# A decoder trunk of GLA, gMLP and two FFNs: half-width level products, a root on another engine, another load order

## The diff under test

The level products of blocks 64 to 1 move only the queries of odd blocks: 64 columns per head instead of 128, stored without gaps in PSUM; the copies to `att` write and read the mask at the odd blocks alone. The three operations that build `root_parts` for gMLP go from GpSimd to VectorE, behind one more cut. `xt` 3 is loaded ahead of units 4 and 5 and the masks, which go later. One cut goes from ahead of the first residual addition to behind the second, at the boundaries into FFN 0 and FFN 1.

```diff
--- before.py
+++ after.py
@@ -449,6 +449,10 @@
 
         NL = len(LEVELS)
 
+        def level_scores(n):
+
+            return ps[:, n % 2, 0:BANK // 2].rearrange("p (h m b) -> p h m b", h=HEADS, b=LEVELS[n])
+
         ATTENTION_CUTS = {5: 4, 6: 5, 7: 6, TILES: 7}
 
         MAIN = [("f0", ffn_order()), ("m", gmlp_order()), ("f1", ffn_order())]
@@ -523,16 +527,17 @@
             sp.dma_start(after[:, :], dram["after"]).then_inc(tri_ld, 16)
             load_xt(2)
             load_x(2)
+            load_xt(3)
             load_unit(4)
-            load_unit(5)
-
             sp.wait_ge(wg_lo_done, 1)
-            sp.dma_start(mask_stage[:, :, :], dram["level_masks"]).then_inc(masks_ld, 16)
-            load_xt(3)
             for i in range(3, TILES):
                 if i + 1 < TILES:
                     load_xt(i + 1)
                 load_x(i)
+                if i == 3:
+                    load_unit(5)
+                if i == 4:
+                    sp.dma_start(mask_stage[:, :, :], dram["level_masks"]).then_inc(masks_ld, 16)
                 if i in (5, 6):
                     load_unit(i + 1)
 
@@ -696,10 +701,11 @@
                 wait(pe, level_kept, n - 1)
                 for hd in range(HEADS):
                     if n < NL:
-                        a = b = zz[:, n % 2, tile(hd)]
+                        b = LEVELS[n]
+                        z = zz[:, n % 2, tile(hd)]
+                        mm = pe.matmul(level_scores(n)[:, hd, :, :], z, level(z, b)[:, :, 1, :], start=True, stop=True)
                     else:
-                        a, b = k_t[:, tile(hd)], q_t[:, tile(hd)]
-                    mm = pe.matmul(ps[:, n % 2, tile(hd)], a, b, start=True, stop=True)
+                        mm = pe.matmul(ps[:, n % 2, tile(hd)], k_t[:, tile(hd)], q_t[:, tile(hd)], start=True, stop=True)
                 mm.then_inc(level_ready, 1)
 
 
@@ -1359,8 +1365,16 @@
                 else:
                     dve.wait_ge(level_kept, n)
                 nc.vector.tensor_copy(tick[:, :], minus_half[:, 0:1])
-                nc.vector.copy_predicated(att[:, :, :], masks[:, (n + 1) % (NL + 1):(n + 1) % (NL + 1) + 1, :].to_broadcast(
-                    [P, HEADS, P]), k4(ps[:, n % 2, :])).then_inc(level_kept, 1)
+                mask = masks[:, (n + 1) % (NL + 1):(n + 1) % (NL + 1) + 1, :]
+                if n < NL:
+                    b = LEVELS[n]
+                    odd = mask.rearrange("p h (m two b) -> p h m two b", two=2, b=b)[:, :, :, 1, :]
+                    nc.vector.copy_predicated(
+                        att[:, :, :].rearrange("p h (m two b) -> p h m two b", two=2, b=b)[:, :, :, 1, :],
+                        odd.to_broadcast([P, HEADS, P // (2 * b), b]), level_scores(n)).then_inc(level_kept, 1)
+                else:
+                    nc.vector.copy_predicated(att[:, :, :], mask.to_broadcast([P, HEADS, P]), k4(ps[:, n % 2, :])
+                                              ).then_inc(level_kept, 1)
 
             def sums_lo(part):
                 for c in range(4):
@@ -1473,18 +1487,31 @@
             heads_normed(1)
             turn_lo(0, 1)
             cut_lo(dve, 15)
-            cuts(st.gla + 2)
+            cuts(st.gla + 1)
             add_residual(1, 0, st.gla)
             for phase, order in MAIN:
                 n = TURN[phase]
                 turn_lo(n, 0)
                 add_residual(n, 1, st.starts[phase])
+                cuts(st.starts[phase] + 2)
                 turn_lo(n, 1)
                 cuts(st.starts[phase] + 3)
                 norm_mean(n)
+                if phase == "m":
+                    cuts(st.starts[phase] + 4)
+                    dve.wait_ge(n_rstd, n)
+                    nc.vector.tensor_tensor(root_ms[:, :], nms[:, n - 1:n], nrstd[:, n - 1:n], ALU.mult
+                                            ).then_inc(root_made, 1)
+                    dve.wait_ge(root_made, 1)
+                    dve.wait_ge(root_zero, 1)
+                    nc.vector.tensor_copy(root_parts[:, 0:2 * ROWS], root_ms[:, 0:1].to_broadcast([P, 2 * ROWS])
+                                          ).then_inc(root_made, 1)
+                    dve.wait_ge(root_made, 2)
+                    nc.vector.tensor_tensor(root_parts[:, 2 * ROWS:3 * ROWS], root_ms[:, 0:1].to_broadcast([P, ROWS]),
+                                            f32(root_parts[:, 0:ROWS]), ALU.subtract).then_inc(root_made, 1)
                 for item, j in order:
                     if st.count(phase, item, j):
-                        cuts(min(st.end(phase, item, j) + AHEAD_LOW, st.ends[phase] + 2))
+                        cuts(min(st.end(phase, item, j) + AHEAD_LOW, st.ends[phase] + (1 if phase == "m" else 2)))
                     if item == "T":
                         panel_lo(phase, j, 4 if phase == "m" else WIDTHS[j] // P)
                     if phase != "m" and item == "u":
@@ -1598,17 +1625,6 @@
             for phase, order in MAIN:
                 n = TURN[phase]
                 norm_root(n)
-                if phase == "m":
-                    pool.wait_ge(n_rstd, n)
-                    nc.gpsimd.tensor_tensor(root_ms[:, :], nms[:, n - 1:n], nrstd[:, n - 1:n], ALU.mult
-                                            ).then_inc(root_made, 1)
-                    pool.wait_ge(root_made, 1)
-                    pool.wait_ge(root_zero, 1)
-                    nc.gpsimd.tensor_copy(root_parts[:, 0:2 * ROWS], root_ms[:, 0:1].to_broadcast([P, 2 * ROWS])
-                                          ).then_inc(root_made, 1)
-                    pool.wait_ge(root_made, 2)
-                    nc.gpsimd.tensor_tensor(root_parts[:, 2 * ROWS:3 * ROWS], root_ms[:, 0:1].to_broadcast([P, ROWS]),
-                                            f32(root_parts[:, 0:ROWS]), ALU.subtract).then_inc(root_made, 1)
                 for item, j in order:
                     if phase == "m" and (item, j) == ("v", EJ - 1):
                         pool.wait_ge(v_ms, 1)
```

## The computation

```python
D_MODEL, SEQ, DEPTH = 1024, 1024, 2            # D_FF = 2816, gMLP width 6144, GLA: 4 heads, dk 128, dv 256

def gla_mixer(h, w_in, w_gate2, b_gate, g_norm, w_out):
    proj = h @ w_in                            # q, k, v, g_out, a_lr
    ...
    log_a = jax.nn.log_sigmoid((a_lr @ w_gate2 + b_gate).astype(jnp.float32)) / GLA_TAU
    ...
    def step(state, inp):
        qc, kc, vc, lc = inp
        bcum = jnp.cumsum(lc, axis=2)
        o_inter = jnp.einsum('bhcd,bhde->bhce', qc * jnp.exp(bcum), state)
        diff = bcum[:, :, :, None, :] - bcum[:, :, None, :, :]
        decay = jnp.exp(jnp.where(causal[:, :, None], diff, -jnp.inf))
        attn = jnp.einsum('bhtd,bhsd,bhtsd->bhts', qc, kc, decay)
        o = o_inter + jnp.einsum('bhts,bhse->bhte', attn, vc)
        ...
    o = rms_norm(o, g_norm) * jax.nn.silu(g_out.reshape(B, S, H, dv))
    return o.reshape(B, S, H * dv) @ w_out

def gmlp_mixer(h, w_in, b_in, ln_g, ln_b, w_s, b_s, w_out):
    z = jax.nn.gelu(h @ w_in + b_in)
    u, v = z[..., :E], z[..., E:]
    v = layer_norm(v, ln_g, ln_b)
    ...
    return (u * sv.reshape(B, S, E)) @ w_out

def reference(x, ...):
    h = x
    for i in range(DEPTH):                     # layer 0: GLA, layer 1: gMLP
        h = h + mixer_i(rms_norm(h, norm_mix[i]))
        h = h + swiglu(rms_norm(h, norm_ffn[i]), w_ffn_gate[i], w_ffn_up[i], w_ffn_down[i])
    return rms_norm(h, norm_final)
```

## The kernel as it stood

| stretch, us | PE busy, us | VectorE busy, us | granted clock of TensorE | DMA share |
|---|---|---|---|---|
| 20 to 40 (first tiles) | 17.64 | 10.72 | 0.91 | 0.99 |
| 40 to 60 | 17.41 | 12.58 | 0.91 | 0.33 |
| 60 to 80 | 20.00 | 13.20 | 1.00 | 0.46 |
| 175 to 200 (into FFN 0) | 21.54 | 17.67 | 0.93 | 0.82 |
| 200 to 230 | 29.06 | 29.77 | 1.00 | 0.99 |
| 300 to 340 (into gMLP) | 36.66 | 34.53 | 0.96 | 1.00 |
| 380 to 420 (into FFN 1) | 38.24 | 35.63 | 1.00 | 0.92 |

### Profiler output for the unedited kernel

One profiled execution on the slowest core, in us unless ns is written; L12 is line 12 of the kernel. 1 busy time (PEld: TensorE's weight loads), 2 busy tenths in 40 slices (PEclk: granted clock), 3 DMA queues, 4 the chain that ended last, 5 costly groups with the idle time before them and its releaser, 6 DMA issues.

```text
span 512.6 us, 6077 instructions; the slowest of 8 cores (509.2 to 512.6 us)
## 1 busy us (share of the span) xinstructions
PE 478.0 (93%) x2317; PEld 392.8 (77%) x2317; DVE 402.2 (78%) x361; ACT 349.5 (68%) x368; POOL 68.0 (13%) x63
## 2 busy tenths in 40 slices
PE   0987999999999979999999979999999899999995
PEld 0766888888889848778888758878888678888883
DVE  2745877675597488999978787999999889998873
ACT  3565778655762448887877469878787389777741
POOL 0033322222500107130000060010000010000000
PEclk9989999999999989999999999999999999999999
DMA  7993443646994479999999999999999889999801
GB/s 171 306 302 141 156 174 124 215 129 230 282 314 164 160 251 256 334 340 347 341 338 339 331 343 335 331 343 340 346 332 329 288 263 331 346 330 347 293 0 41
DMA packets 22732, 136.89 MB, mean 267 GB/s; under 512 B 2704, under 2 KB 3216, under 8 KB 8112
## 3 DMA queue, kind: packets, MB, share of 16 engines
q1 hardware_dynamic: 22432, 135.76, 79.6%
q0 software_dynamic: 272, 0.75, 0.6%
HBM read 135.98 MB, written 0.52 MB: 266 GB/s over the span
## 4 chain that ended last, share of the span: by engine, by line
PE 53%; issue 20%; DVE 14%; DMA 6%; POOL 3%; ACT 2%; SPq 2%; POOLq 0%; DVEq 0%; ACTq 0%
PE ps L443 15%; PE ps L445 15%; PE ps L444 15%; DVE low L423 9%; DMA xt_raw<-xt 6%; PE ps L702 1%; SPq L502 1%; POOL nrstd L1591 1%; PE ps L745 1%; POOL xt_raw L1552 1%; PE ps L858 1%; PE ps L597 1%; PE ps L883 1%; PE ps L598 1%; DVE a_lo L1418 1%
## 5 line engine op out<-in xcount | busy, mean ns | idle before, releaser
L423 DVE TENSOR_TENSOR low<-raw,high 128x2048 fp32r<-128x2048 f32 x114 | 259.7, 2319 | 5.5 <-ACT high L418 5.5
L418 ACT ACTIVATE high<-raw 128x2048 fp32r<-128x2048 f32 x114 | 215.6, 1912 | 20.2 <-PE ps L445 20.2
L443 PE MATMUL ps<-high,a_hi 128*128 128x512 f32 (+1 forms) x352 | 138.9, 395 | 14.7 <-DVE low L436 13.0
L445 PE MATMUL ps<-high,a_lo 128*128 128x512 f32 (+1 forms) x352 | 135.6, 385 | 0.0
L444 PE MATMUL ps<-low,a_hi 128*128 128x512 f32 (+1 forms) x352 | 135.4, 385 | 0.0
L443 PEld LDWEIGHTS ps<-high,a_hi 128*128 128x128 f32 x352 | 67.3, 191 | 29.9 <-DVE low L436 13.4
L445 PEld LDWEIGHTS ps<-high,a_lo 128*128 128x128 f32 x352 | 67.1, 191 | 13.5
L444 PEld LDWEIGHTS ps<-low,a_hi 128*128 128x128 f32 x352 | 67.4, 191 | 12.2
L443 PE MATMUL ps<-high,ht_hi 128*128 128x512 f32 x136 | 54.6, 402 | 0.6 <-DVE ht_lo L1467 0.6
L445 PE MATMUL ps<-high,ht_lo 128*128 128x512 f32 x136 | 53.9, 396 | 0.0
L444 PE MATMUL ps<-low,ht_hi 128*128 128x512 f32 x136 | 53.8, 396 | 0.0
(11 more groups left out here) (184 smaller groups left out, 611.3 us busy)
## 6 DMA issues: line engine op xcount, KB each, us to landing
raw<-w SPq DMA_DIRECT2D x114, 1024.0 KB, 10.4
raw<-w SPq DMA_DIRECT2D x8, 512.0 KB, 9.7
xt_raw<-xt SPq DMA_DIRECT2D x7, 512.0 KB, 7.7
xr<-x SPq DMA_DIRECT2D x7, 512.0 KB, 4.4
xr<-x SPq DMA_DIRECT2D x7, 256.0 KB, 5.9
xt_raw<-xt SPq DMA_DIRECT2D x2, 256.0 KB, 7.2
h<-x SPq DMA_DIRECT2D x1, 512.0 KB, 16.1
mask_stage<-level_masks SPq DMA_DIRECT2D x1, 512.0 KB, 16.0
```

Of the source, the lines that this page charges most:

```text
L418: nc.scalar.activation(w_hi(u), w_raw(u), ACT.Copy).then_inc(hi_done, 1)
L423: nc.vector.tensor_tensor(w_lo(u), w_raw(u), f32(w_hi(u)), ALU.subtract).then_inc(lo_done, 1)
L443: pe.matmul(out, s_hi, m_hi, start=first, stop=False)
L445: return pe.matmul(out, s_lo, m_hi, start=False, stop=last)
```

## A guess before measuring

TensorE, nearly always busy from 60 us on, was taken as the bound: 2 + 3.5 + 3 + 1.5 = 10 us, less about 1 for waits on cuts, gave 505.0 us, between 500.5 and 510.5.

## On the chip

The edit saved 1.4% of the run time.

The changed kernel took 506.90 us, median of 4 runs (506.46 to 507.28), beside 513.93 us for the kernel before: a ratio of 0.9864, 95% interval [0.9847, 0.9881], 7.0 us less. The span of the slowest core went from 512.6 to 504.0 us. In some executions the cores of one die hold a lower granted clock and the time is longer (527.85 us once for the kernel before, 551.46 us once for the one with two cuts ahead of the first residual addition): the ratios leave these out, and in the set of runs of the last two experiments every execution was of this kind, so their times bear no verdict, and their traces are read on core 0, whose granted clock was 1.00 in the stretches shown.

A forecast was written before the change was run, and what follows sets the result against it.

The forecast's parts named there:

- Level products: GLA levels on TensorE: seven of eight move half the columns, 3.1 us if columns count, little if weight loads pace; took 2.
- Load order: Fourth transposed tile lands some 10 us sooner; TensorE's 2.6 us wait goes, the clock dip gives about 1 more: 3.5 us.
- Root: Ahead of gMLP: on VectorE the three operations end before TensorE is ready, removing its 3.3 us wait; took 3 us.
- The feared delay of VectorE's cuts: Part of the worst case: doubly strided small-block copies and the root on VectorE delay cuts by 2 us more.
- Residual additions: At two of three boundaries one cut of about 2.3 us goes behind the first addition; of 3.7 us waits, took 1.5.
- What comes back: Over the whole kernel, about 1 us of the 10 us gain returns as waits on cuts.
- The rival that did not come: In the FFN, TensorE 10 us ahead meets weights not landed, loses all; cuts 2 us later: 516 us, no separate chance.

The follow-up runs named there:

- the last two experiments: The kernel before with only the narrow level products and masked copies, 556.47 us; the changed kernel with 64 stationary columns in its level products too, 551.61 us.

## Looking back

### Why the total was near and the terms were not

The time forecast was 505.0 us, measured were 506.9: 7.0 us gained where 9 were forecast. The direction, the waits that would go or shrink, and the bound by TensorE were right; every term of the sum was off. That their errors made up for each other in part is luck.

**Main cause.** The gain is TensorE's idle time and the slow clock behind it, taken away at three places, and next to none of it is the half-width levels. With the root put back on GpSimd the gain shrank by 3.6 us (ratio 0.9935 against 0.9864); with two weight cuts ahead of the residual again by 2.2 us (0.9907); with the old load order by 2.0 us (0.9902); with full-width levels and copies by 0.2 us (0.9868, no difference that the intervals can tell). These add up to 8.0 against the 7.0 of the whole; each is uncertain by more than 1 us either way. Run side by side, the first three took 3.7, 2.0 and 1.5 us more than the kernel with full-width levels.

The profiles of the slowest cores say the same in another way. TensorE's waits, the one for the first weights included, fell from 27.9 to 24.3 us. The mean granted clock rose from 0.985 of 512.6 us to 0.993 of 504.0 us: an estimate of (1 - 0.985) x 512.6 = 7.7 us lost to the clock before and 3.5 after. These 3.6 and 4.2 us are 7.8 of the 8.6 us by which the span shrank.

**Level products: forecast 2 us, measured 0.1 to 0.2.** The prediction said that seven levels would give 3.1 us if time goes by columns and little if the weight loads set the pace, and took 2. This choice between two prices is what failed: halving the moving columns left the pace nearly as it was. A level of four heads is eight passes, each with a load of its own. With 128 moving and 128 stationary columns it takes 0.89 us and the product behind it 0.23; with 64 moving columns 0.84 and 0.28, the same 1.12 us together. With 64 stationary columns too (a kernel that leaves out half of the scores) the level takes 0.61 us, and 0.068 us a pass when two levels stand back to back, against 0.108 (1.73 us for 16) with 128; the recorded loads took 138 ns instead of 192. So with 64 moving columns it is the stationary side that sets the pace, and halving the moving side alone had bought 0.003 us a pass (0.111 to 0.108). Whether 64 stationary columns would help without the narrow moving side was not run. The Trainium skill, in "TensorE: Matmul & The Clock Gate", section "LDWEIGHTS (loading the stationary operand)", has the time of a load go by its columns, columns/1.2 ns: an estimate of 107 ns for 128 columns and 53 for 64. The 0.108 us a pass at 128 stationary columns agrees; the 0.068 us at 64 is above it. The masked copies fell from 0.73 to about 0.44 us each on VectorE, and this gave nothing, since TensorE was busy for 22.00 of 22 us there before and after.

**Load order: forecast 3.5 us, measured 2.0.** The forecast was that the fourth transposed tile lands sooner when it is asked for ahead of two weight units and the masks, and that TensorE's wait and the slow clock behind it go. The mechanism was right on the slowest core: its tile took 15.49 us to land, TensorE idled 2.6 us, and the next four full-width products took 0.41 to 0.53 us until the clock was back. The load was issued no earlier after the change (29.39 us against 29.30); it only had less in front of it, and GpSimd began on the tile at 39.70 us instead of 44.86. With the old order restored the wait returned whole, on three of eight cores. The error was to read one core for all. Before, the stretch from tile 1 to the last tile took 60.5 us on one core and 64.8 on another; now it takes 60.5 to 61.3 on each. That is the 3.5 us of the forecast, for the slowest core alone. The new order takes away the lateness of the late cores only, and other things also decide which core ends last.

**Root: forecast 3 us, measured 3.6.** The forecast was the 3.3 us that TensorE waits for GpSimd's last operation, less a little. The three operations took 1.75, 2.19 and 2.16 us on GpSimd and take 0.16, 0.19 and 0.19 us on VectorE. The transpose no longer waits 3.3 us. What the forecast left out is the clock: in the kernel before, the products behind the wait took 0.43 us each instead of 0.23, seven of them, which is 7 x 0.2 = 1.4 us. The pieces of that chain (start us, us, what):

```profile
303.49 2.17 POOL root_parts L1610
...
305.70 0.47 PE ps L842
306.18 0.43 PE ps L443
...
308.74 0.43 PE ps L443
309.16 0.25 PE ps L444
```

From 305.70 to 309.20 us the granted clock was 0.52: 0.43 against 0.23 us is the lower of the clock's two levels, 1.2 GHz, against 2.4. In the changed kernel TensorE runs into this transpose without a wait, and the products ahead of it take 0.23 us. Part of these 3.3 + 1.4 = 4.7 us comes back a little later: the wait for ScalarE's `ln_g` grew from 0.6 to 1.8 us, which leaves 3.5. The feared delay of VectorE's cuts did not show there: the waits for weight cuts are 2.5 us with the root on either engine, as one cut fits into the 2.5 us in which GpSimd takes the root.

**Residual additions: forecast 1.5 us, measured 2.2 by the times and 1.7 to 2.2 by the starts over all cores, counted from the end of attention.** The forecast was that a cut moved behind the first addition takes part of TensorE's wait for it away, at two boundaries. A cut of 2.2 us no longer stands ahead of the addition into FFN 0; the addition begins 4.35 us earlier than before, of which 2.2 had been gained up to the end of attention. The clock belongs here too. Before the change, the products behind that wait (start us, us, what):

```profile
188.10 0.61 DVE h L1426
...
189.98 0.43 PE ps L445
```

And in the changed kernel:

```profile
178.03 2.21 DVE low L423
...
180.28 0.50 PE ps L443
180.78 0.23 PE ps L444
```

The granted clock of this stretch of 25 us went from 0.93 to 1.00 on the slowest core, an estimate of 0.07 x 25 = 1.75 us. Against it, TensorE's waits for cuts grew: those of L423 from 0.8 to 2.5 us over the run, those for `a_lo` from 0.8 to 1.7. VectorE has the same cuts to make, so an addition that is moved ahead leaves others behind. With both cuts ahead again, the waits for `h` were 3.0 us and those for the cuts 2.3 us less, so the waits alone give 0.7 us; the rest of the 2.2 fits the estimate for the clock, which no run took apart. At the boundary into FFN 1 the wait for `h` of 1.7 us became one for a cut of 0.9 us, the granted clock behind it had been 1.00 before too, and the starts show no gain there.

**What comes back: forecast about 1 us, measured more.** On the slowest core the waits for weight cuts, `a_lo` and `ln_g` grew by 1.7 + 0.9 + 1.2 = 3.8 us. This is already inside the numbers above. It was paid by the slow products behind the root and the first residual, for which the forecast had nothing: two errors that nearly cancel. What is left of the 2 us is the levels and the loads, taken too high by 1.8 and 1.5 us, against the root and the residuals, taken too low by 0.6 and 0.7.

**The rival that did not come.** The forecast's worst case was that a TensorE that is ahead runs into weights that have not landed. The DMA engines are as busy as before in FFN 0 (share 0.99, 1.00 before), and TensorE has 30.00 of 30 us there. Being 7 us ahead, it met no wait for a weight transfer: being busy was not being late.

### What to carry to other kernels

Before halving the columns of small products, find out which side sets the pace of a pass: here the moving side alone gave 3%, the stationary side on top of it 37%, and even then the next product of full width gave most of the gain back. A single wait of 2 to 3 us on TensorE can cost up to nearly as much again in slow products behind it, on some cores and not on others, so look for it first, and price it with the products after it. Read such a wait on all cores before pricing it. When two runs are compared by when something starts, count from a common event ahead of the edit: here the runs differed by 0.4 to 0.7 us before they reached it.

### What the runs showed of the hardware

- A pass of f32 operands with 128 stationary columns took 0.108 us with 64 moving columns and 0.111 with 128, over a series of 16 (1.73 and 1.78 us); with 64 by 64 it took 0.068 us (1.08 us).
- A full-width product behind a level with 64 stationary columns took 0.43 us, with the granted clock at 1.00, where it took 0.28 behind one with 128 stationary and 64 moving columns and 0.23 behind one with 128 of both; what it waits for was not tried. So 0.43 us for such a product is not always the clock.
- A multiplication of 128x1 f32 took 1.75 us on GpSimd and 0.16 us on VectorE; a cast of 128x64 took 2.19 and 0.19 us.
- On the slowest cores, after waits of 2.0 to 3.3 us the following full-width products ran at about 0.43 us each for some 1.8 to 5.1 us (four products after 2.6 us, seven and, in another run, twelve after 3.3 us); behind one of 1.7 us the granted clock stayed at 1.00. After the same wait of 2.0 us the granted clock of the stretch was 0.93 on five cores and 1.00 on three.
- Stepped masked copies of 128x256 took 425 to 731 ns, median 445, where 128x512 without steps took 730.
